# A gated delta-rule layer's first steps on VectorE: two small copies placed ahead of the weight's low halves, and the state's clearing placed later

**Profiler page.** One profiled execution on the slowest core, in us unless ns is written; L12 is line 12 of the kernel. 1 busy time (PEld: TensorE's weight loads), 2 busy tenths in 40 slices (PEclk: granted clock), 3 DMA queues, 4 the chain that ended last, 5 costly groups with the idle time before them and its releaser, 6 DMA issues.

```text
span 2017.7 us, 30031 instructions
## 1 busy us (share of the span) xinstructions
PE 1993.0 (99%) x11917; PEld 1608.7 (80%) x11917; DVE 1148.4 (57%) x1896; ACT 821.7 (41%) x1293; POOL 3.8 (0%) x6
## 2 busy tenths in 40 slices
PE   9999999999999999999999999999999999999998
PEld 6776698888888887788888888777777678888888
DVE  6455467633556766657643555877666565424532
ACT  5447454333334454454323333643443432212222
POOL 0000000000000000000000000000000000000000
PEclk9999999999999999999999999999999999999999
DMA  5112023223223211122222324111111122323221
GB/s 192 63 53 84 22 84 105 91 89 112 87 82 123 69 63 63 63 84 84 99 93 100 104 73 145 42 45 42 64 43 43 43 84 105 104 84 104 86 102 63
DMA packets 26992, 165.58 MB, mean 82 GB/s; under 512 B 3200, under 2 KB 3328, under 8 KB 11008
## 3 DMA queue, kind: packets, MB, share of 16 engines
q1 hardware_dynamic: 25872, 161.69, 23.5%
q10 hardware_dynamic: 1008, 2.30, 0.4%
HBM read 160.83 MB, written 2.10 MB: 81 GB/s over the span
## 4 chain that ended last, share of the span: by engine, by line
PE 88%; DVE 6%; ACT 3%; issue 1%; DMA 0%; SPq 0%; DVEq 0%; ACTq 0%
PE bank L474 25%; PE bank L476 24%; PE bank L475 24%; PE bank L1127 2%; PE bank L745 1%; ACT hH L1324 1%; DVE hL L2092 1%; PE bank L951 1%; PE bank L772 1%; PE bank L975 1%; DVE x L2088 1%; ACT wH L1324 1%; PE bank L761 1%; PE bank L1216 1%; PE bank L1214 1%
## 5 line engine op out<-in xcount | busy, mean ns | idle before, releaser
L474 PE MATMUL bank<-hH,wH 128*128 128x512 f32 x1368 | 552.2, 404 | 2.7 <-DVE hL L2054 2.6
L476 PE MATMUL bank<-hH,wL 128*128 128x512 f32 x1368 | 533.6, 390 | 0.0
L475 PE MATMUL bank<-hL,wH 128*128 128x512 f32 x1368 | 533.0, 390 | 0.0
L1324 ACT ACTIVATE wH<-raw 128x2048 fp32r<-128x2048 f32 (+3 forms) x199 | 294.2, 1488 | 116.1 <-PE bank L476 105.1
L474 PEld LDWEIGHTS bank<-hH,wH 128*128 128x128 f32 x1368 | 257.6, 188 | 69.3 <-issue 14.8
L476 PEld LDWEIGHTS bank<-hH,wL 128*128 128x128 f32 x1368 | 257.4, 188 | 54.5
L475 PEld LDWEIGHTS bank<-hL,wH 128*128 128x128 f32 x1368 | 257.9, 189 | 46.1
L2003 DVE TENSOR_TENSOR wL<-raw,wH 128x2048 fp32r<-128x2048 f32 x96 | 219.7, 2289 | 125.6 <-ACT wH L1324 125.6
L474 PE MATMUL bank<-mH,wH 128*128 128x512 f32 (+1 forms) x610 | 233.1, 382 | 0.0
L476 PE MATMUL bank<-mH,wL 128*128 128x512 f32 (+1 forms) x610 | 232.9, 382 | 0.0
L475 PE MATMUL bank<-mL,wH 128*128 128x512 f32 (+1 forms) x610 | 232.9, 382 | 0.0
(11 more groups left out here) (346 smaller groups left out, 2789.4 us busy)
## 6 DMA issues: line engine op xcount, KB each, us to landing
raw<-in_ffn_up SPq DMA_DIRECT2D x44, 1024.0 KB, 4.9
raw<-in_mlp_up SPq DMA_DIRECT2D x16, 1024.0 KB, 4.9
raw<-in_mlp_down SPq DMA_DIRECT2D x16, 1024.0 KB, 4.9
raw<-in_ffn_down SPq DMA_DIRECT2D x16, 768.0 KB, 4.3
raw<-in_odd_in SPq DMA_DIRECT2D x12, 1024.0 KB, 4.9
raw<-in_dn_qkv SPq DMA_DIRECT2D x12, 1024.0 KB, 4.9
raw<-in_ffn_down SPq DMA_DIRECT2D x16, 640.0 KB, 3.9
raw<-in_even_in SPq DMA_DIRECT2D x7, 1024.0 KB, 4.9
```

The costliest lines, as they stand in the source:

```text
L474: mm(out, a, c, start=first, stop=False, skip_group_check=joined)
L475: mm(out, a, d, start=False, stop=False, skip_group_check=joined)
L476: return mm(out, b, c, start=False, stop=last, skip_group_check=joined)
L1324: return nc.scalar.activation(out, in_, func, **kw)
```

**Old kernel.**

- median of 3 runs: 2019.94 us (2019.5 to 2020.75)
- the profiled execution: 2019.7 us, its span 2017.7 us
- TensorE matmuls (PE), busy: 1993.0 us, 99% of the span
- VectorE (DVE), busy: 1148.4 us, 57%
- ScalarE (ACT), busy: 821.7 us, 41%
- chain that ended last: PE 88%, DVE 6%, ACT 3%

**Task.**

```python
proj = h @ w_in                       # q, k, v, z and the gates' inputs b, a
qkv = silu(causal_depthwise_conv(proj[..., :3 * DN_WIDTH], conv_w))     # 4 taps
q, k = l2_normalize(q), l2_normalize(k)
beta = sigmoid(b)
g = -exp(a_log) * softplus(a + dt_bias)
gc = cumsum(g)                        # within each chunk of 64 tokens
decay = exp(where(causal, gc[..., :, None] - gc[..., None, :], -inf))
lower = where(strict, (k * beta) @ k.T * decay, 0)
sol = triangular_solve(lower + eye, [v * beta, k * beta * exp(gc)])
u, w = sol
...
state = 0
for each chunk:
    v_new = u - w @ state
    o = (q * exp(gc)) @ state + ((q @ k.T) * decay) @ v_new
    state = state * exp(gc_last) + k_dec.T @ v_new
```

**Patch.** Two things are moved on VectorE. The copies rowsG and rowsB stand at steps 7 and 8 in place of 10 and 11. Within a step `gates(t)` comes before the eviction of a projection tile and before the low half, so rowsG is now copied before the first low half (step 7), and rowsB before the eviction at step 8 and before the second low half (step 9). The four operations that clear S stood ahead of step 0 and now stand one each at the head of steps 27, 29, 31 and 33. No operation is added or left out, and no other engine's list is changed.

```diff
@@ gates(t), on VectorE
                 if t == 6:
                     key_minus(0)
-                if t == 10:
+                if t == 7:
                     dve.wait_ge(*at("dn.rows_turned"))
                     nc.vector.tensor_copy(rowsG[:], bank[6][0:64, P:2 * P]).then_inc(*tick("dn_gate_dve", "dn.rows"))
-                if t == 11:
+                if t == 8:
                     key_rows(0)
@@ VectorE's begin of the delta layer
             evicted(4)
             gate_logs()
-            for p in range(4):
-                nc.vector.memset(S[:, 2 * p:2 * p + 2, :], 0.0).then_inc(*tick("scan_dve", f"scan.state{p}.-1"))
             for t in range(208 + len(out_begin)):
+                if t in (27, 29, 31, 33):
+                    p = (t - 27) // 2
+                    nc.vector.memset(S[:, 2 * p:2 * p + 2, :], 0.0).then_inc(*tick("scan_dve", f"scan.state{p}.-1"))
                 for p, n in scans_at(t, 0):
                     scan_right(p, n)
```

**After the run.** The kernel needs nearly the same time, 0.19% less.

| | kernel before | kernel after |
|---|---|---|
| median of 19 executions each | 2020.5 us (2019.07 to 2025.17) | 2016.94 us (2015.9 to 2018.27) |
| the profiled execution | 2019.7 us, span 2017.7 us | 2017.73 us, span 2015.8 us |
| TensorE matmuls, busy | 1993.0 us | 1992.8 us |

The ratio is 0.9981, with a 95% interval of 0.9975 to 0.9988: 2.4 to 5.1 us less, 3.8 us by the ratio and 3.6 us by the medians. The two profiled executions differ by only 2.0 us (2019.7 and 2017.73). That gap between medians and profiles is what the experiments are about.

What follows compares the result with a forecast made beforehand. The prediction took TensorE to bound the kernel almost everywhere; 2019.94 us minus the 1.79 us idle time, with 0 for the clearing, gave 2018.15 us, predicted as 2018.2 us, with a range of 2017.0 to 2019.5 us.

Steps and rivals of the forecast that it cites:

- the wait for rowsG would go: Before the spread of rowsG, TensorE's whole idle time of 1.79 us goes, with about 1.1 us to spare.
- the copy's time was set by the last tap ahead of it: VectorE, step 7: the copy follows the last tap, ending at 1312.92 us, takes 0.28 us; rows ready at about 1313.2 us.
- The copy of beta's rows: RowsB is needed two k-steps and 2.3 us of small matmuls later; one low half of 1.22 us between leaves it in time.
- the gain lasts to the end: Downstream nothing seemed tied to an absolute time, so the 1.79 us should last to the kernel's end.
- TensorE sits idle only once: TensorE bounds the kernel almost everywhere and idles once, 1.79 us before the spread of rowsG.
- the clearing is worth nothing: VectorE gets back 1.09 us, but its wait for ScalarE's tap grows from 0.46 to about 1.5 us: worth 0.
- the one term in the sum: TensorE's idle time before the spread of rowsG, 1.79 us, taken off the kernel's time in full.
- a way to a slower kernel: VectorE hands step 8's second half and eviction over late; TensorE stalls or loses clock: 2021.7 us; over 0.2% slower, chance 0.02.
- The level from which the forecast counted: The whole kernel's time before the change, 2019.94 us, from which 1.79 us was taken.

**Why the prediction was right about the place and wrong about the size.**

The main cause of the measured outcome: the early copy of the gates' rows takes away a wait of TensorE ahead of the first pair's preparation, and with it a stretch of TensorE's lower clock that the wait brought on in many executions. Moving the two copies alone gave 2016.65 us against 2020.8 us, the whole gain (the ratio is 0.9981 as for the whole change); filling the wait with useless matmuls and leaving everything else gave 2019.14 us. So of the 4.15 us between these medians about 1.7 us is granted clock (2020.8 minus 2019.14; that interval is wide, from nothing to 3.6 us) and about 2.5 us is the wait.

- That the wait for rowsG would go was right. The profile of before shows 1.79 us of it and the one after none, and the spread starts 1.94 us earlier.
- That the copy's time was set by the last tap ahead of it was right: forecast at 1312.92 us and done at about 1313.2 us, measured from 1312.81 us to 1313.09 us. The copy of beta's rows at 1314.15 us was in time as well, and no new wait of TensorE came in behind it.
- That the gain lasts to the end was right: in the pair of profiles the spread starts 1.94 us earlier and the span is 1.9 us shorter. That TensorE sits idle only once was not right. The profile of before has 0.41 us more at 1289 us and 3.8 us in waits behind the spread, but the profile after has the same ones, so nothing came of it.
- That the clearing is worth nothing was right. VectorE's wait for ScalarE's tap grew from 0.46 to 1.50 us, as forecast, and with the clearing alone moved the kernel took 2020.63 us against 2020.8 us.
- The step that failed is the size of the one term in the sum. The prediction took the wait as 1.79 us because one profiled execution had it so. That execution had an earlier stretch of low clock, from 1302 to 1305.5 us (granted clock 0.52), which held TensorE back while VectorE's chain went on. In an execution without that stretch, of the kernel with the copies at their old place, the wait was 3.12 us. The earlier low clock was hidden in the wait: it held TensorE back by 1.33 us, made the wait shorter by as much, and cost nothing up to the spread, which started 17.17 us after the first block of small matmuls in both.
- The second fault is that the sum ended at the wait. The clock's answer to the wait was named only as a way to a slower kernel, though the wait was there before and not after. In the profile with the 3.12 us wait, the granted clock was 0.53 over the 7 us behind it, and the same work took 2.95 us longer. The Trainium skill says of this, in TensorE: Matmul & The Clock Gate, Part 1, that "the default state is throttled, and activity releases the throttle"; this trace agrees in so far as the clock, which stood at 1.00 through the wait and fell about half a microsecond behind it, was full again from 1323 us on, with TensorE at work all the while. The stretch at 1302 us came with TensorE counted busy throughout, so being busy as the profile counts it did not keep the clock there.
- The level from which the forecast counted was 2019.94 us, a median of three executions; the later medians of the same kernel were 2020.5 and 2020.8 us. The low level from which it counted was luck on its side: from 2020.5 us the same sum gives 2018.7 us, another 0.6 us from the measured time. The kernel before is itself spread over 2018.64 to 2022.49 us in 27 executions; that this comes from low-clock stretches that some executions have and others have not is argued from the mean clocks, not shown. The forecast of 2018.2 us with a floor of 2017.0 us missed 2016.94 us, and the forecast difference was half of the measured one.

The kernel after is spread as well, from 2015.9 to 2018.27 us. Its profiled execution with the early stretch has a span of 2015.8 us, and the one with only the copies moved and without that stretch 2014.5 us. Of these 1.3 us, 0.3 us were there before the early stretch (the first block of small matmuls starts at 1298.90 and 1298.58 us). From that block to the spread it takes 15.29 us with the stretch and 14.30 us without: with the wait gone the early low clock is no longer hidden, and it cost 1.0 us here. Not tried was a kernel without that early stretch.

What stays open is how often each stretch comes. The mean clock of an execution shows that there was one, not where, and only five executions have a trace. The late stretch stands in one of them, that with only the clearing moved; the profile of before had a wait of 1.79 us and the full clock behind it. That the late stretch comes in other executions of the kernel before as well is inferred from their mean clocks and from the gain of the filled wait. Nor is the wait the only thing that brings the clock down: 11 of 19 executions of the kernel after still have a mean below 1.000.

**What to carry to other kernels.**

A wait of TensorE with small matmuls behind it, as here, is to be priced as its length plus what the clock may take behind it, and the length itself is to be read from more than one execution: if a low-clock stretch lies ahead of it, the other engines gained on TensorE there, and without the stretch the wait is longer by what the stretch cost TensorE (1.33 us here). The list of executions with their mean granted clock tells whether the profiled one is typical; here 15 of 27 executions of the kernel before had a mean clock of 0.998, and the profiled one had 0.999. Work that TensorE needs next belongs ahead of work that it needs later, even where the later work is large.

**What the runs showed of the hardware.**

Seven useless matmuls of 128x512 in front of a wait made the kernel 1.66 us faster in the median (2020.8 to 2019.14 us) and brought executions with a mean granted clock of 1.000, of which the bare wait had none in 38. In the profile of the kernel with only the clearing moved, TensorE waited 3.12 us at a granted clock of 1.00, and then worked for nearly 7 us at the lower level. The clock also fell with little idle time ahead of it (0.41 us, 13 us earlier): in the profile of before TensorE was counted busy for all of 1295 to 1302 us, ending with 64 very small matmuls in about 2 us, and the next 3.5 us ran at a granted clock of 0.52. In two other profiles with the same matmuls there the clock stayed at 1.00. A TensorE that the profile counts as busy thus isn't always one that keeps its clock, and the same code keeps it in one execution and loses it in the next.
